# Key norms of a fused decoder step: sums of squares, root and inverse per half instead of per block

### What does this kernel compute?

```python
def rms_norm(x, g):
    xf = x.astype(jnp.float32)
    xf = xf * lax.rsqrt(jnp.mean(xf * xf, axis=-1, keepdims=True) + RMS_EPS)
    return xf.astype(x.dtype) * g

h = rms_norm(x, norm_g) @ w_in
q, k, v, u, g_attn, g_pool = jnp.split(h, cuts, axis=-1)
q = rms_norm(q.reshape(b, t, N_HEADS, HEAD_DIM), q_g)
k = rms_norm(k.reshape(b, t, N_HEADS, HEAD_DIM), k_g)     # 16 heads of 64: the part changed here
v = v.reshape(b, t, N_HEADS, HEAD_DIM)
...
# stick-breaking attention over new and cached keys, a pooling branch, gates, w_out, SwiGLU
```

### Which lines change?

Before, each of the eight key blocks has its own product with a 128x128 matrix of heads, whose result stands on all 128 partitions, its own root and its own inverse. After, the four blocks of a half are squared into four lanes; four products with a 128x32 selection put their sums of squares into four strips of 32 rows of one PSUM bank; one root and one inverse serve the half; then one product per block (32 rows by 128 columns of the selection) spreads the inverse back over the 128 partitions in the same bank, from which VectorE multiplies the keys. The norms of a half's blocks stood at ticks 3, 5, 7 and 9 behind its last chunk; they now stand at 8, 9, 10 and 11, with the sums at 4, the root at 5 and the inverse at 6. The selection is a new input, loaded by one DMA; three memsets of GpSimd for the matrix of heads are gone, and two lanes of scratch are added.

```diff
@@ -40,6 +40,7 @@
 
 
 KV_BANKS = COL // P
+HEAD_ROWS = P // KV_BANKS
 
 
 C_IDENT = 0
@@ -125,7 +126,7 @@
 BIAS, SIZE, SUM, WEIGH, TURN_W, APPLY = 1, 2, 3, 4, 6, 8
 
 
-KEY_TICKS = 2
+K_SUM_AT, K_ROOT_AT, K_INVERT_AT, K_SPREAD_AT, K_NORM_AT = 4, 5, 6, 7, 8
 QUERIES_AT = [END[KV_LAST[0]] + 10, END[KV_LAST[0]] + 13]
 Q_ROOT, Q_TURN = 2, 4
 AT_FIRST = END[KV_LAST[1]] + 17
@@ -385,6 +386,14 @@
     of_row = own[np.minimum(r % s.QW, s.OWN - 1)]
     c[:, s.C_MASK:s.C_MASK + s.SEQ] = np.where(token[None, :s.SEQ] < of_row[:, None], 0.0, MASKED)
     return c
+def head_selection():
+    p = np.arange(P)
+    select = np.zeros((P, HEAD_ROWS + P), np.float32)
+    select[:, :HEAD_ROWS] = p[:, None] // HD == np.arange(HEAD_ROWS)
+    select[:, HEAD_ROWS:] = (p % HEAD_ROWS)[:, None] == p // HD
+    return select
 
 
 SAMPLE_FIRST = True
...
@@ -713,7 +724,12 @@
                 return (kv_done, (KV_BANKS - 1) * i + b + 1) if b < KV_BANKS - 1 else (used, KV_LAST[i] + 1)
 
             halves_of = [divmod(c, KV_BANKS) for c in range(2 * KV_BANKS)]
-            norm_step = lambda t, lag: [c for c, (half, b) in enumerate(halves_of) if END[KV_LAST[half]] + KEY_TICKS * b + lag == t]
+            halves_at = lambda t, lag: [half for half in range(2) if END[KV_LAST[half]] + lag == t]
+            banks_at = lambda t, lag: [c for c, (half, b) in enumerate(halves_of) if END[KV_LAST[half]] + b + lag == t]
+            key_step = lambda half, b=0: (KV_BANKS + 1) * half + b + 1
+            KEYS_NORMED = key_step(1, KV_BANKS)
             value_step = lambda t, lag: [c for c, (half, b) in enumerate(halves_of) if END[KV_LAST[2 + half]] + b + lag == t]
 
             STORED = s.REQ + (s.REQ > 0)
@@ -752,6 +768,7 @@
                         load(n)
                     if n == CONST_AT:
                         sp.dma_start(mem.const[:, :], a["const"][:, 0:s.C_WIDTH]).then_inc(const_in, 16)
+                        sp.dma_start(mem.select[:, :], a["select"]).then_inc(select_in, 16)
                         if s.REQ:
                             sp.dma_start(mem.pages[:, :], a["pages"][:, 0:s.REQ * NPAGE]).then_inc(pages_in, 16)
                     if n == s.PSC_AT:
@@ -854,12 +871,25 @@
 
                     nc.tensor.matmul(K_SUM[:, 0:s.TOK], mem.ones[:, :], mem.total[:, :], start=True, stop=True).then_inc(stats_made, 1)
 
-                def sum_keys(c):
-
-                    pe.wait_ge(k_squared, c + 1)
-                    if c:
-                        pe.wait_ge(k_rooted, c)
-                    nc.tensor.matmul(K_SUM[:, 0:s.TOK], mem.heads[:, :], mem.lane[c % 2][:, :], start=True, stop=True).then_inc(k_summed, 1)
+                def sum_keys(half):
+                    pe.wait_ge(k_squared, KV_BANKS * (half + 1))
+                    if half:
+                        pe.wait_ge(k_normed, key_step(half - 1, KV_BANKS))
+                    else:
+                        pe.wait_ge(select_in, 16)
+                    for b in range(KV_BANKS):
+                        mm = nc.tensor.matmul(K_SUM[b * HEAD_ROWS:(b + 1) * HEAD_ROWS, 0:s.TOK], mem.select[:, 0:HEAD_ROWS],
+                                              mem.lane[b][:, :], start=True, stop=True)
+                    mm.then_inc(k_summed, 1)
+                def spread_keys(c):
+                    half, b = halves_of[c]
+                    pe.wait_ge(k_normed, key_step(half, b))
+                    rows = slice(b * HEAD_ROWS, (b + 1) * HEAD_ROWS)
+                    nc.tensor.matmul(K_SUM[:, 0:s.TOK], mem.select[rows, HEAD_ROWS:HEAD_ROWS + P], mem.lane[0][rows, :],
+                                     start=True, stop=True).then_inc(k_summed, 1)
 
                 def turn_values(c):
 
@@ -867,7 +897,7 @@
                     if c:
                         pe.wait_ge(v_placed, c)
                     else:
-                        pe.wait_ge(k_rooted, 2 * KV_BANKS)
+                        pe.wait_ge(k_normed, KEYS_NORMED)
                     src = mem.lane[c % 2]
                     for b in range(s.NB):
                         rows = s.tile_rows(b)
...
@@ -1039,8 +1069,10 @@
                     tr.then_inc(turned, 1)
 
                 def steps(t):
-                    for c in norm_step(t, 1):
-                        sum_keys(c)
+                    for half in halves_at(t, K_SUM_AT):
+                        sum_keys(half)
+                    for c in banks_at(t, K_SPREAD_AT):
+                        spread_keys(c)
                     for c in value_step(t, 1):
                         turn_values(c)
                     if t - Q_TURN in QUERIES_AT:
@@ -1095,14 +1127,15 @@
                     nc.scalar.activation(mem.rstd_x[:, :], mem.rstd_x[:, :], ACT.Sqrt).then_inc(rooted, 1)
 
                 def square_keys(c):
+                    half, b = halves_of[c]
                     act.wait_ge(kv_kept, c + 1)
-                    if c >= 2:
-                        act.wait_ge(k_normed, KEY_STEPS * (c - 1))
-                    nc.scalar.square(mem.lane[c % 2][:, :], mem.kT[:, c, 0:s.TOK]).then_inc(k_squared, 1)
-
-                def root_keys(c):
-                    act.wait_ge(k_summed, c + 1)
-                    nc.scalar.activation(mem.lane[c % 2][:, :], K_SUM[:, 0:s.TOK], ACT.Sqrt, scale=1.0 / HD,
+                    if half:
+                        act.wait_ge(k_normed, key_step(half - 1, KV_BANKS))
+                    nc.scalar.square(mem.lane[b][:, :], mem.kT[:, c, 0:s.TOK]).then_inc(k_squared, 1)
+                def root_keys(half):
+                    act.wait_ge(k_summed, key_step(half))
+                    nc.scalar.activation(mem.lane[0][:, :], K_SUM[:, 0:s.TOK], ACT.Sqrt, scale=1.0 / HD,
                                          bias=mem.c(C_EPS)).then_inc(k_rooted, 1)
 
                 def square_unit(n):
...
@@ -1319,9 +1352,9 @@
                         silu((i - B_FF) // 2)
 
                 def steps(t):
-                    for c in norm_step(t, 2):
-                        root_keys(c)
-                    for c in norm_step(t, 0):
+                    for half in halves_at(t, K_ROOT_AT):
+                        root_keys(half)
+                    for c in banks_at(t, 0):
                         square_keys(c)
                     for c in value_step(t, 2):
                         place_values(c)
@@ -1414,18 +1447,20 @@
                         if c >= 2:
                             dve.wait_ge(v_turned, c - 1)
                         else:
-                            dve.wait_ge(k_normed, KEY_STEPS * 2 * KV_BANKS)
+                            dve.wait_ge(k_normed, KEYS_NORMED)
                     to = mem.kT[:, c, 0:s.TOK] if i < 2 else mem.lane[c % 2][:, :]
                     nc.vector.tensor_tensor(to, ps[:, b, 0:s.TOK], mem.rstd_x[:, :], ALU.mult).then_inc(kv_kept, 1)
 
+                def invert_keys(half):
+                    dve.wait_ge(k_rooted, half + 1)
+                    nc.vector.reciprocal(mem.lane[0][:, :], mem.lane[0][:, :]).then_inc(k_normed, 1)
                 def norm_keys(c):
-                    dve.wait_ge(k_rooted, c + 1)
-                    inv = mem.lane[c % 2][:, :]
-                    nc.vector.reciprocal(inv, inv).then_inc(k_normed, 1)
-                    dve.wait_ge(k_normed, KEY_STEPS * c + 1)
+                    half, b = halves_of[c]
+                    dve.wait_ge(k_summed, key_step(half, b + 1))
                     keys = mem.kT[:, c, 0:s.TOK]
-                    nc.vector.scalar_tensor_tensor(out=keys, in0=keys, scalar=mem.par[:, G_K:G_K + 1], in1=inv, op0=ALU.mult,
-                                                   op1=ALU.mult).then_inc(k_normed, 1)
+                    nc.vector.scalar_tensor_tensor(out=keys, in0=keys, scalar=mem.par[:, G_K:G_K + 1], in1=K_SUM[:, 0:s.TOK],
+                                                   op0=ALU.mult, op1=ALU.mult).then_inc(k_normed, 1)
 
                 def join(i):
                     if not s.HALVES:
@@ -1679,7 +1714,9 @@
                         finish(i - B_DOWN)
 
                 def steps(t):
-                    for c in norm_step(t, 3):
+                    for half in halves_at(t, K_INVERT_AT):
+                        invert_keys(half)
+                    for c in banks_at(t, K_NORM_AT):
                         norm_keys(c)
                     for c in value_step(t, 0):
                         if c % KV_BANKS >= 2:
@@ -1733,11 +1770,7 @@
                 for zeroed in (mem.total, mem.total_o):
                     nc.gpsimd.memset(zeroed[:, :], 0.0).then_inc(total_steps, 1)
                 nc.gpsimd.memset(mem.ones[:, :], 1.0).then_inc(total_steps, 1)
-                nc.gpsimd.memset(mem.heads[:, :], 0.0).then_inc(total_steps, 1)
-                pool.wait_ge(total_steps, TOTAL_ZEROED + 2)
-                for at in (0, HD):
-                    nc.gpsimd.memset(mem.heads[at:at + HD, at:at + HD], 1.0).then_inc(total_steps, 1)
-                pool.wait_ge(total_steps, ONES_MADE)
```

(20 more changed lines are left out.)

### What did one profiled run look like?

How to read it: one execution, slowest core, us unless ns; L and a number is a source line. 1 busy time by engine, 2 the same in 40 slices (tenths; PEclk the granted TensorE clock), 3 DMA queues, 4 the chain that set the end, 5 groups by cost and what they waited for, 6 DMA issues and landing times.

```text
span 832.1 us, 10250 instructions; the slowest of 8 cores (798.4 to 832.1 us)
## 1 busy us (share of the span) xinstructions
PE 762.7 (92%) x3751; PEld 532.7 (64%) x3751; DVE 636.6 (76%) x687; ACT 562.3 (68%) x687; POOL 63.1 (8%) x70
## 2 busy tenths in 40 slices
PE   3999999987788599699999999999999999999998
PEld 3777777775566587476766656565666655555565
DVE  4877987865666625799979888788788887788796
ACT  5767776755555225787888777777677776667684
POOL 3500000025143200000000000000000000000000
PEclk9999999987899757899999999999999999999999
DMA  8999999979897517999999999999999999999994
GB/s 235 301 338 320 339 295 327 323 238 332 312 328 250 171 27 240 285 337 338 340 332 338 329 334 334 333 336 331 334 329 337 328 341 330 339 326 346 326 411 180
DMA packets 70652, 255.17 MB, mean 307 GB/s; under 512 B 8365, under 2 KB 8621, under 8 KB 70400
## 3 DMA queue, kind: packets, MB, share of 16 engines
q1 hardware_dynamic: 65616, 236.67, 85.6%
q0 software_dynamic: 4976, 17.75, 6.5%
HBM read 252.74 MB, written 1.70 MB: 306 GB/s over the span
## 4 chain that ended last, share of the span: by engine, by line
DMA 43%; PE 30%; DVE 13%; ACT 8%; issue 5%; SPq 0%; POOL 0%; ACTq 0%; DVEq 0%; POOLq 0%
DMA many_raw<-weights 31%; PE ps L776 19%; DMA raw_first<-weights 10%; DVE many_w_lo L1365 9%; PE ps L794 7%; ACT many_w_hi L1079 6%; DMA many_kc<-cache_k,many_index_k 2%; PE ps L996 1%; DVE many_lane L1424 1%; PE ps L935 1%; DMA k_new<-many_k_out 1%; PE ps L926 1%; PE ps L952 0%; DVE many_sum_s L1533 0%; DVE many_kT L1427 0%
## 5 line engine op out<-in xcount | busy, mean ns | idle before, releaser
L1365 DVE TENSOR_TENSOR many_w_lo<-many_raw,many_w_hi 128x1024 fp32r<-128x1024 f32 x240 | 292.1, 1224 | 75.3 <-ACT many_w_hi L1079 72.3
L1079 ACT CAST many_w_hi<-many_raw 128x1024 fp32r<-128x1024 f32 x240 | 250.0, 1047 | 93.4 <-DMA many_raw<-weights 61.9
L1365 DVE TENSOR_TENSOR many_w_lo<-raw_first,many_w_hi 128x1024 fp32r<-128x1024 f32 x204 | 248.7, 1224 | 67.4 <-ACT many_w_hi L1079 65.6
L1079 ACT CAST many_w_hi<-raw_first 128x1024 fp32r<-128x1024 f32 x204 | 213.8, 1049 | 87.8 <-DMA raw_first<-weights 49.1
L776 PE MATMUL ps<-many_w_hi,many_h_x 128*96 128x512 f32 x704 | 228.0, 405 | 9.7 <-DVE many_w_lo L1365 7.0
L776 PEld LDWEIGHTS ps<-many_w_hi,many_h_x 128*96 128x96 f32 x704 | 107.7, 163 | 78.2 <-DVE many_w_lo L1365 40.5
L776 PE MATMUL ps<-many_w_lo,many_h_x 128*96 128x512 f32 x352 | 140.0, 398 | 0.0
L776 PE MATMUL ps<-many_w_hi,many_act_x 128*96 128x512 f32 x352 | 113.3, 403 | 3.5 <-DVE many_w_lo L1365 2.7
L794 PE MATMUL ps<-many_xb_hi,many_w_hi 128*128 128x132 f32 x256 | 79.5, 311 | 13.0 <-DVE many_w_lo L1365 13.0
L776 PE MATMUL ps<-many_w_hi,many_xb_hi 128*96 128x512 f32 (+1 forms) x192 | 81.8, 426 | 0.8 <-DVE many_w_lo L1365 0.8
L776 PE MATMUL ps<-many_w_hi,many_xb_lo 128*96 128x512 f32 (+1 forms) x192 | 79.2, 412 | 0.0
(11 more groups left out here) (186 smaller groups left out, 610.4 us busy)
## 6 DMA issues: line engine op xcount, KB each, us to landing
many_raw<-weights SPq DMA_DIRECT2D x240, 512.0 KB, 14.2
raw_first<-weights SPq DMA_DIRECT2D x204, 512.0 KB, 13.7
x_raw<-xT SPq DMA_DIRECT2D x1, 776.0 KB, 6.2
many_psc<-pool_scale SPq DMA_DIRECT2D x1, 768.0 KB, 6.9
many_x_own<-x_own SPq DMA_DIRECT2D x1, 768.0 KB, 9.9
y<-many_y SPq DMA_DIRECT2D x4, 192.0 KB, 9.3
k_new<-many_k_out POOLq DMA_DIRECT2D x1, 384.0 KB, 6.9
v_new<-many_v POOLq DMA_DIRECT2D x2, 184.0 KB, 5.8
```

Of the source, the lines that this page charges most:

```text
L1079: nc.scalar.copy(hi(n)[:, :, :], raw(n)[:, :, :]).then_inc(hi_made, 1)
L1365: nc.vector.tensor_tensor(lo(n)[:, :, :], raw(n)[:, :, :], hi(n)[:, :, :].bitcast(F32), ALU.subtract).then_inc(lo_made, 1)
```

### How long did it take before?

| | before |
|---|---|
| time, median of 3 (lowest to highest) | 835.07 us (833.67 to 836.66) |
| the profiled execution's own time | 833.99 us |
| its span (core 0, the slowest) | 832.1 us |
| spans of cores 1 to 7 | 798.4, 823.8, 803.9, 820.2, 827.3, 802.1, 816.1 us |
| TensorE busy on core 0 | 762.7 us (92%) |
| VectorE busy on core 0 | 636.6 us (76%) |
| ScalarE busy on core 0 | 562.3 us (68%) |
| DMA on core 0 | 255.17 MB, mean 307 GB/s |

### What did the forecast say?

The prediction took core 0, the slowest at 832.1 us, to set the time. From 835.1 us it took 1 us for the first half and 0 for the second: about 834 us, between 829 and 839 us.

### Did it help?

New time over old: 1.008, so slower.

The changed kernel takes 841.93 us (median of 9, 836.26 to 864.34); the kernel before takes 834.87 us in the same comparison (median of 9). The ratio is 1.008, with a 95% interval of 1.0048 to 1.0112: slower by a small amount that is clear of the noise, and outside the predicted range. On the chip of the second set of experiments the same kernel took 845.31 us against 838.32 us, a ratio of 1.0101 (1.007 to 1.0132).

A forecast was written before the change was run, and what follows sets the result against it.

The forecast's parts named there:

- The first half gains about 1 us: First half, core 0: TensorE's 2.0 us wait for squares goes, less four spreads of about 0.25 us.
- The second half ends its last norm between 1 us earlier and 2 us later, so it brings nothing: Second half: two ticks later, about 2.8 us of TensorE, against three inverses less (2.9 us) and serial waits; gain 0.
- What counts is when the last norm ends, since store and gather follow it: Second half: chain from last key norm over store (6.92 us) and gather (12.61 us) to first scores at 199.43 us.
- The rival: Second half: last norm slips both ticks, nothing won back, gather and cached attention 3 to 4 us later, 838.5 us; no chance given.
- Nothing changes behind the gather on core 0: Core 0 after the gather of cached pages: no change in time claimed.
- Core 5 gains about 8 us without setting the end: Core 5: inverses of 3.35 us each, some 20 us off VectorE; about 8 us gained, but not setting the end.
- Only core 0 counts: Whole kernel: the time is core 0's, 832.1 us against 827.3 us for the next one, core 5.

The follow-up runs named there:

- the second set of experiments: Follow-up runs on one chip: change in one half only, the kernel before with its sums run twice, and the changed kernel again; kernel before there 838.32 us.

### Why was the prediction wrong?

It forecast 834 us, between 829 and 839, as most likely no difference; the kernel took 841.93 us against 834.87, a ratio of 1.008 (1.0048 to 1.0112), slower.

**The main cause** lies in the second half, in where the steps stand and not in their work: TensorE now waits there for the shared inverse, and the cores that end last pay for it later on. With the change in the second half alone the kernel took 845.47 us, a ratio of 1.0071 (1.004 to 1.0103); with the change in the first half alone 837.41 us, 0.9999 (0.9977 to 1.0021). With the changed arithmetic kept, but the second half's spreads and norms set three ticks later and every second spread put in a second PSUM bank, it took 838.39 us, 1.0006 (0.9984 to 1.0029). That run changed the bank and the ticks together; which of the two does more was not tried. The shared sums, root and inverse therefore cost nothing by themselves.

**What happens at the norms.** The root, the cast of a weight chunk, its split, the inverse and the first spread follow one another over three engines, with one tick for each step. TensorE stood still for 2.73 us in front of the first spread on core 0, and for 3.2 us on core 4; in the kernel before it waited 2.1 us for squares on core 0. Behind this wait core 0 ran at the granted clock of 0.50 (1.2 GHz) from 171.7 to 182.0 us, TensorE busy all the time, and a chunk's six products took 2.8 us instead of 1.4. Eleven ticks took 20.6 us; in the kernel before, with its own arithmetic moved to the same eleven ticks, they took 16.3 us, with a longest wait of 0.5 us and no time at the lower clock. ScalarE's waits for TensorE (13.3 us between 160 and 185 us instead of 7.0) and the weight stream of 270 GB/s instead of 282 are what follows from this. On core 0 the other three spreads did not wait for the norms before them, so four hand-overs through one bank are not the cause there. With the second half three ticks earlier they did wait, 1.8 us. The Trainium skill, "PSUM — Partial Sum Buffer", section "PSUM bank collisions raise a hardware error", wants accesses of different engines to one PSUM bank kept apart by semaphores. The changed kernel keeps to that, and these 1.8 us are the largest price of it that a trace of core 0 shows.

**How it reaches the end on core 0.** Not by lateness. The last norm ended 5.3 us later, but the first cached scores started at 196.40 us instead of 199.43, at 203 us both kernels were at the same chunk, and when the first half of the value blocks was kept they were level (258.27 and 258.48 us). The kernel with the later spreads and two banks, which has no loss, was there only at 259.71 us. From there until the second half of the value blocks is kept the changed kernel took 74.8 us instead of 67.3, and 69.7 with the later spreads and two banks. Of this stretch 70.5 us were at the granted clock of 0.50, against 41.0 and 47.8. So the 7.3 us of core 0 (835.8 to 843.1 us) arise between 258 and 333 us, with TensorE at half its clock nearly throughout. What TensorE did before the clock fell at 253.6 us: it waited 2.81 us for the value blocks, 1.24 us in the kernel before. This wait of 2.8 us stands in three traces, of the changed kernel, of the change in the second half alone and of the changed kernel with its gathers moved ahead, and in none of the others. The Trainium skill, "TensorE: Matmul & The Clock Gate", section "HAM oscillation — how this bites in real kernels", says that waits of TensorE between groups of matmuls bring its clock down and leave the next group to run cold. The trace agrees here, for right behind the wait sixteen cached scores took 1.93 us instead of 1.07. But a wait of this length does not always do it: behind 2.86 us of waiting until 244.86 us the clock of the changed kernel stayed up, while in the kernel before it fell behind the same wait, at 246.3 us. That fall did not hurt, as it was over at 253.1 us.

**How it reaches the end on core 4.** Here the lateness goes on. The first scores with the new keys started at 179.5 us, where the five traces without a loss have 167.7 to 173.0 us; TensorE then waits for gathered pages, as it does in the kernel before, and the first half of the value blocks was kept at 264.4 us, against 252.1 to 260.2. With the gathers moved ahead of norms and store it was kept at 256.9 us, and core 4 had a median of 829.1 us, the 829.3 of the kernel before on that chip. On the chip of the main comparison core 4 is the core with the higher median, 837.4 us, and core 0 has 835.5, so the 841.93 us measured there owe at least as much to core 4.

**What stays open.** By which steps the wait near 170 us brings on the wait and the long stretch at half clock from 254 us was not separated by a run. The kernel before, the changed kernel and that with the later spreads end their 2.86 us of waiting within 1.2 us of one another (244.6, 244.9 and 245.7 us), and whether the clock falls right behind it or only later may hang on so little. So part of the size of the loss on core 0 can be chance of this arrangement; this is argued and not shown. With the gathers moved ahead, the norms took as long (20.4 us), the clock rose again between 261 and 275 us, and core 0 had a median of 840.0 us instead of 835.0.

Point by point:

- *The first half gains about 1 us.* Not seen, but small: 0.9999 (0.9977 to 1.0021) with the change there alone, an interval that a gain of 1 us (0.9988) also fits. TensorE's wait of 2.0 us for the squares went as foreseen. In its place came 1.2 us of waits for norms, and this half's last norm ends at 97.88 us instead of 97.96. A wait taken away is not a gain as long as the same chain holds the same tick.
- *The second half ends its last norm between 1 us earlier and 2 us later, so it brings nothing.* This is the step that failed. The last norm ended 5.3 us later (179.85 instead of 174.55 us), and the half cost the whole 0.7 to 1%. Two ticks had been priced at 2.8 us, their two chunks' products at full clock, against three inverses saved and fewer serial waits. But one chunk's products alone took 2.8 us, at the lower clock, and the wait for the inverse was in no term. From the last key block's copy to the last norm it took 20.6 us instead of 13.7; the half began 1.5 us earlier, which leaves the 5.3 us, to rounding.
- *What counts is when the last norm ends, since store and gather follow it.* Wrong for core 0. In the kernel before, with the norms alone moved to tick 11, the last norm ended 3.5 us later on core 0 and two executions took 836.9 and 838.2 us, beside 837.05: no loss seen. In the changed kernel the store landed in 2.7 us instead of 6.92, the gather started only 1.0 us later, and the first cached scores 3.0 us earlier. With the gathers ahead of norms and store core 0 still had 840.0 us. The chain that ended last in the profile of before ran over this path, but it had slack. For core 4, which the prediction left out, the path does count.
- *The rival: the last norm slips both ticks, the gather starts 3 to 4 us later, 838.5 us.* The right sign, by a wrong way on core 0 and with too small a size.
- *Nothing changes behind the gather on core 0.* Wrong, and the second step that failed: the 7.3 us of core 0 show between 258 and 333 us, through TensorE's clock.
- *Core 5 gains about 8 us without setting the end.* It does not set the end, but it gained only 1.3 us (829.1 to 827.8). The inverses took 20 us less of VectorE there, and VectorE was not what the core waited for: between 170 and 215 us ScalarE's wait for TensorE's key products grew from 7.4 to 11.6 us.
- *Only core 0 counts.* Core 4 was left out of the sum. It has the same stall, and on the chip of the main comparison it ended last in five of the nine executions.

### What carries over to other kernels?

When a result is made step by step over several engines with in-order queues, look at what stands in front of each step in its engine's order. A cast and a split of the main stream between the root, the inverse and the spread made the first spread late, though less work was done in total. Give such steps a few ticks of distance before counting the saved instructions. Look in the trace which of the hand-overs is waited for: here it was one of four. And follow a delay to a later point that both kernels pass: on one core 5.3 us were gone some 25 us later, on another they were not, and the time of the first was lost in quite another stage, in which TensorE ran at half its clock. Ask of a change near a stage of small matmuls whether TensorE gets a longer wait just ahead of it.

### What did the runs show of the hardware?

- TensorE stayed at a granted clock of 0.50 for 75 us (253.6 to 328.7 us) while it was busy nearly all the time: between 258 and 334 us 71.77 of 76 us, in this line of core 0 after the change.

```profile
258.00:334.00 76.00, 71.77 (x395) 57.42 (x388) 33.01 (x71) 25.42 (x52) 11.76 (x13) 0.53 0.47 142
```

  In the same stretch of the kernel before it was busy for 65.86 us at a clock of 0.73. High busy time alone did not bring the clock back here.
- A wait of TensorE of the same length, 2.86 us, ended at 244.57 us in one kernel and at 244.86 us in the other. The granted clock fell at 246.3 us in the first and stayed at 1.00 until 253.6 us in the second.
- The store of the keys (384 KB) landed in 2.7 us in the changed kernel, in 6.92 us in the kernel before, and in 12.3 us with the gathers issued ahead of it.
- One inverse takes 0.97 us on 132 columns, 1.47 us on 212 and 3.35 us on 512.
